# Reordering the input projection and adaLN tiles of layer 0, and GpSimd's small loads

**Trace summary.** One profiled execution on the slowest core, in us unless ns is written; L12 is line 12 of the kernel. 1 busy time (PEld: TensorE's weight loads), 2 busy tenths in 40 slices (PEclk: granted clock), 3 DMA queues, 4 the chain that ended last, 5 costly groups with the idle time before them and its releaser, 6 DMA issues.

```text
span 1533.1 us, 22377 instructions
## 1 busy us (share of the span) xinstructions
PE 1389.4 (91%) x9007; PEld 687.2 (45%) x9065; DVE 591.3 (39%) x1308; ACT 326.1 (21%) x618; POOL 105.9 (7%) x158
## 2 busy tenths in 40 slices
PE   4799798889999999889899988897999999998994
PEld 1345556434444444344444445473454444443441
DVE  1125625323333343333446255353334334333333
ACT  1101422112212122121310334211122122211222
POOL 3400000000000000000221053100000000000002
PEclk9999989999999999999999999999999999999997
DMA  9997653699999999999995445729999999999993
GB/s 323 364 340 250 246 219 138 284 385 419 419 405 418 411 419 419 399 406 382 387 292 187 148 165 179 285 114 371 387 419 417 411 419 404 419 402 411 419 416 125
DMA packets 106247, 514.53 MB, mean 336 GB/s; under 512 B 9577, under 2 KB 10772, under 8 KB 56096
## 3 DMA queue, kind: packets, MB, share of 16 engines
q1 hardware_dynamic: 100112, 498.03, 82.0%
q0 software_dynamic: 6032, 15.06, 3.0%
HBM read 507.68 MB, written 2.24 MB: 333 GB/s over the span
## 4 chain that ended last, share of the span: by engine, by line
PE 68%; DMA 20%; DVE 5%; ACT 3%; issue 2%; SPq 2%; POOL 0%; DVEq 0%; ACTq 0%
PE bank L1127 25%; DMA big<-in_w_up_dram 17%; PE bank L742 10%; PE bank L1150 7%; PE bank L1115 6%; PE bank L1159 5%; PE bank L730 4%; DMA big<-in_w_in_attn_dram 2%; PE bank L1071 2%; PE bank L757 2%; DMA big<-in_w_ada_dram 1%; SPq L507 1%; PE bank L1080 1%; PE bank L710 1%; ACT big L1361 1%
## 5 line engine op out<-in xcount | busy, mean ns | idle before, releaser
L1127 PE MATMUL bank<-big 128*32 128x512 f32 (+2 forms) x2304 | 407.7, 614 | 52.0 <-DMA big<-in_w_up_dram 50.3
L1127 PEld LDWEIGHTS bank<-big 128*32 128x32 f32 (+2 forms) x2304 | 137.4, 128 | 317.0 <-issue 317.0
L1150 PE MATMUL bank<-big 128*32 128x512 f32 (+1 forms) x1152 | 204.4, 597 | 0.0
L742 PE MATMUL bank<-big,hT 128*128 128x512 f32 (+1 forms) x416 | 177.1, 586 | 8.1 <-DMA big<-in_w_in_attn_dram 5.2
L1115 PEld LDWEIGHTS bank<-onehot,big 128*128 128x128 bf16 x2688 | 151.2, 98 | 44.4 <-issue 44.4
L1115 PE MATMUL bank<-onehot,big 128*128 128x128 bf16 x2688 | 168.4, 219 | 0.0
L1422 ACT ACTIVATE big<-bank,sl 128x512 bf16<-128x512 f32 x108 | 74.2, 687 | 348.0 <-PE bank L1150 348.0
L1863 DVE TENSOR_TENSOR big<-big,bank 128x256 f32<-128x256 f32 x56 | 23.6, 421 | 318.7 <-ACT big L1414 318.7
L1159 PE MATMUL bank<-big,back 128*128 128x512 bf16 x594 | 137.3, 379 | 3.1 <-issue 0.3
L1889 DVE SCALAR_TENSOR_TENSOR xn<-bank,sl,big 128x512 f32<-128x512 f32 x108 | 81.1, 751 | 128.1 <-ACT big L1422 128.1
L742 PEld LDWEIGHTS bank<-big,hT 128*128 128x128 f32 x416 | 79.8, 193 | 103.9 <-issue 96.9
(11 more groups left out here) (314 smaller groups left out, 1068.4 us busy)
## 6 DMA issues: line engine op xcount, KB each, us to landing
big<-in_w_gate_dram SPq DMA_DIRECT2D x128, 1024.0 KB, 11.5
big<-in_w_up_dram SPq DMA_DIRECT2D x128, 1024.0 KB, 13.7
big<-in_w_down_dram SPq DMA_DIRECT2D x128, 1024.0 KB, 14.1
big<-in_w_ada_dram SPq DMA_DIRECT2D x23, 2048.0 KB, 11.9
big<-in_w_in_rec_dram SPq DMA_DIRECT2D x8, 2048.0 KB, 11.7
big<-in_w_in_attn_dram SPq DMA_DIRECT2D x4, 2048.0 KB, 16.4
big<-in_w_out_attn_dram SPq DMA_DIRECT2D x2, 2048.0 KB, 11.1
big<-in_w_out_rec_dram SPq DMA_DIRECT2D x2, 2048.0 KB, 12.0
```

The costliest lines, as they stand in the source:

```text
L742: mm = pe.matmul(bk[:, 0:w.shape[2]], hT[:, c, g * P:(g + 1) * P], w[:, c, :], start=(c == 0), stop=(c == KC - 1))
L1127: mm = pe.matmul(gub[r, :], hg[:, b, c, r], gu_slot[RING[l][(n0 + q) % U]][:, :, c, :], start=(c == 0), stop=(c == KC - 1))
L1150: mm = pe.matmul(yb[half][r, :], hsT[:, f, r], d_slot[(n0 + q) % U][:, f, half * 512:(half + 1) * 512], start=(f == 0), stop=(f == 1))
```

**Timings so far.**

| what | value |
|---|---|
| median of three runs | 1536.05 us (1535.72, 1536.05, 1536.11) |
| profiled execution, span from first to last instruction | 1533.1 us (no other time is recorded for it) |
| TensorE busy, whole span | 1389.4 us, 91% |
| VectorE / ScalarE / GpSimd busy | 591.3 / 326.1 / 105.9 us |
| loads through SyncE's queue | 498.03 MB, 82.0% of 16 engines |
| loads through GpSimd's queue | 15.06 MB, 3.0% of 16 engines |
| highest rate in a 38 us slice | 419 GB/s |
| first 2 MB tiles, issue to landing | 11.9 us (w_ada, median), 16.4 us (w_in_attn, median) |
| TensorE in 41 to 56.5 us | busy 15.50 us, granted clock 0.89 |
| TensorE in 60.5 to 65.68 us | busy 0.02 us |
| TensorE in 81.3 to 122 us | busy 40.70 us, granted clock 1.00 |

**Reference program.**

```python
def adaln(cvec, w, b):                       # w: 1024 x 6144
    m = jax.nn.silu(cvec) @ w + b
    return jnp.split(m[:, None, :], N_MOD, axis=-1)

sh1, sc1, g1, sh2, sc2, g2 = adaln(c, w_ada[l], b_ada[l])
h = modulate(rmsnorm(xs, norm_mix[l]), sh1, sc1)
q_a, k_a, v_a, q_b, k_b, v_b = split_cols(h @ w_in, ATTN_SPLITS)   # w_in: 1024 x 2304
...  # attention (rotary angles on the latent q_a, k_a; a bias table for q_b, k_b)
xs = xs + g1 * out
xs = xs + g2 * ffn(l, modulate(rmsnorm(xs, norm_ffn[l]), sh2, sc2))
```

**Modification.** In `MID` the projection tiles 1 to 4 each move to an earlier place: tile 1 ahead of `ada` 4 and 5, tile 2 right behind these, tile 3 behind `ada` 7, and tile 4 behind `ada` 9. The loads follow the same order. At the end `nab` comes ahead of the four last gates. Of GpSimd's twelve loads of gains and biases three stay at the start, under a semaphore of their own, and nine follow the rows for the gates; all loads behind these (masks, router weights, bias table, caches) wait until projection tile 1 has been taken out of its banks.

```diff
--- before.py
+++ after.py
@@ -151,10 +151,10 @@
     stages = []
 
     PRE = [("ada", 0), ("ada", 1), ("mod", 0), ("ada", 2), ("ada", 3), ("mod", 1)]
-    MID = [("in", 0), ("filt", 0), ("ada", 4), ("ada", 5), ("in", 1)] + [("gate", i) for i in range(4)]
-    MID += [("filt", 1), ("ada", 6), ("ada", 7), ("in", 2), ("mod", 2), ("filt", 2), ("ada", 8), ("ada", 9)]
-    MID += [("in", 3), ("mod", 3), ("filtw", 0), ("filtw", 1), ("ada", 10), ("ada", 11), ("in", 4)]
-    MID += [("gate", i) for i in range(4, 8)] + [("nab", 0), ("nab", 1), ("spec", 0), ("spec", 1), ("spec", 2)]
+    MID = [("in", 0), ("filt", 0), ("in", 1), ("ada", 4), ("ada", 5), ("in", 2)] + [("gate", i) for i in range(4)]
+    MID += [("filt", 1), ("ada", 6), ("ada", 7), ("in", 3), ("mod", 2), ("filt", 2), ("ada", 8), ("ada", 9)]
+    MID += [("in", 4), ("mod", 3), ("filtw", 0), ("filtw", 1), ("ada", 10), ("ada", 11)]
+    MID += [("nab", 0), ("nab", 1)] + [("gate", i) for i in range(4, 8)] + [("spec", 0), ("spec", 1), ("spec", 2)]
 
 
     UNITS = [(0, True, hk, 0, 4) for hk in range(2)] + [(0, False, r, 0, 4) for r in range(2)]
@@ -345,7 +345,7 @@
         cst0_in, cst_in, cst2_in = sem("cst0_in"), sem("cst_in"), sem("cst2_in")
         ada3_in = sem("ada3_in")
         x_in = sem("x_in")
-        small_in, gain_in = sem("small_in"), sem("gain_in")
+        small_in, gain_in, gain0_in = sem("small_in"), sem("gain_in"), sem("gain0_in")
         cvec_in = sem("cvec_in")
         brow_in, bkeep_in = sem("brow_in"), sem("bkeep_in")
         wt_in = [sem(f"wt_in{s}") for s in range(4)]
@@ -577,11 +577,17 @@
 
             pool.memset(cT[:, :, :], 0.0).then_inc(c_ready, 1)
             pool.memset(gsave[:, :], 0.0).then_inc(row_zero, 1)
-            for i, (w, l) in enumerate([("norm_mix", 0), ("norm_mix", 1), ("norm_ffn", 0), ("norm_ffn", 1)]):
-                pool.dma_start(gain[:, i, :], A[w][l].rearrange("(p c) -> p c", c=KC)).then_inc(gain_in, 16)
-            for l in range(2):
-                for i, v in enumerate((0, 1, 3, 4)):
-                    pool.dma_start(bmod[:, l, i, :], A["b_ada"][l, v * D:(v + 1) * D].rearrange("(p c) -> p c", c=KC)).then_inc(gain_in, 16)
+            def load_gain(i, s):
+                w, l = ("norm_mix", "norm_ffn")[i // 2], i % 2
+                pool.dma_start(gain[:, i, :], A[w][l].rearrange("(p c) -> p c", c=KC)).then_inc(s, 16)
+
+            def load_bias(l, i, s):
+                v = (0, 1, 3, 4)[i]
+                pool.dma_start(bmod[:, l, i, :], A["b_ada"][l, v * D:(v + 1) * D].rearrange("(p c) -> p c", c=KC)).then_inc(s, 16)
+
+            load_gain(0, gain0_in)
+            load_bias(0, 0, gain0_in)
+            load_bias(0, 1, gain0_in)
             pool.dma_start(fw1, A["filt_w1"][0]).then_inc(filt_in, 16)
             pool.dma_start(fw2, A["filt_w2"][0]).then_inc(filt_in, 16)
             pool.dma_start(fw3, A["filt_w3"][0]).then_inc(filt_in, 16)
@@ -596,6 +602,12 @@
                 for half in range(2):
                     r, c = 2 * ROWS * i + ROWS * half, v * D + half * 512
                     pool.dma_start(gsave[r:r + G, :], A["b_ada"][1, c:c + 512].unsqueeze(0).to_broadcast([G, 512])).then_inc(bkeep_in, 16)
+            for i in range(1, 4):
+                load_gain(i, gain_in)
+            for l in range(2):
+                for i in range(2 * (1 - l), 4):
+                    load_bias(l, i, gain_in)
+            drained(pool, J["in", 1, 0] + 1)
             pool.dma_start(lmask[:, :], A["lmask"]).then_inc(small_in, 16)
             pool.dma_start(sink[:, :], row(A["sink_a"][0], 8)).then_inc(small_in, 16)
             for l in range(2):
@@ -1563,7 +1575,10 @@
                     bk = take(dve, j + h)
                     src = bk[:, :].rearrange("p (c q r) -> p c r q", c=4, q=NT)[:, :, 0:G, :]
                     dve.tensor_reduce(mod[:, l, i, 4 * h:4 * h + 4, :], src, AX, ALU.add).then_inc(ev_done, 1)
-                dve.wait_ge(gain_in, 16 * 12)
+                if (i, l) in ((0, 0), (1, 0)):
+                    dve.wait_ge(gain0_in, 16 * 3)
+                else:
+                    dve.wait_ge(gain_in, 16 * 9)
                 drained(dve, j + 1)
                 m = mod[:, l, i, :, :]
                 link(dve.scalar_tensor_tensor(out=m, in0=m, scalar=float(i % 2), in1=bmod[:, l, i, :].unsqueeze(2).to_broadcast([P, KC, G]),
```

**After the run.** Run time went up by 0.61%.

| | before | after |
|---|---|---|
| median of six runs | 1536.66 us | 1547.83 us |
| lowest and highest | 1535.72, 1541.34 us | 1544.93, 1554.92 us |
| profiled execution: its own time / its span | not recorded / 1533.1 us | 1547.89 / 1545.9 us |
| TensorE busy, whole span | 1389.4 us | 1398.8 us |
| loads through SyncE's / GpSimd's queue | 498.03 / 15.06 MB | 498.03 / 15.06 MB |

The kernel became slower: ratio 1.0061, 95% interval 1.0043 to 1.0078, some 9.4 us (the two medians lie 11.2 us apart, but single executions of either kernel spread over 6 to 10 us). The same bytes are loaded. A single span is no measure of an effect this size: the kernel of experiment 1, without GpSimd's wait, starts attention 2.5 us before the old one in its profiled execution and still has a span 4.4 us longer, 1537.5 us against 1533.1. The time at which an event of layer 0 occurs is the better reading.

What follows compares the result with a forecast made beforehand. Loads were taken to bound the kernel's front up to 65.7 us, TensorE what follows. Gains of 3.4 us (left of 6.9) and 0.5, less 0.5 lost, gave 3.4 us: 1532.6 us, range 1529.6 to 1536.0.

Steps and rivals of the forecast that it cites:

- the pause before tile 1: TensorE before and in projection tile 1: 5.16 us of waiting and 1.7 us of low clock go, 6.9 us.
- VectorE's uncovered tail: After adaLN 11: rotary work no longer hidden by the last projection tile; attention copies begin at 140.0, 3.4 us left.
- 0.5 us at the start: At the start: nine of twelve small loads leave the stretch where adaLN 1 is awaited, some 0.5 us gained.
- tile 3 lands near 96, about when it is wanted: 0 to 2 us lost: From near 71 us: GpSimd's delayed loads, 4.7 us, join 7.5 MB of queued loads, 19 us; 0 to 2 us lost.
- strongest adverse case: Delayed loads share queues worse, tile 3 5 us late, 1.7 us low clock, tail stays: near 1539.3 us; chance of slower 0.08.

Runs made afterwards that it cites:

- experiment 1: The changed kernel without GpSimd's wait for projection tile 1, so its later small loads go out near 46 us again; 1535.92 us, ratio 0.998 to the kernel before.

**Why the prediction was wrong.**

**The main cause.** The kernel became slower because GpSimd's 26 small loads (1.7 MB), which the change holds back until projection tile 1 is done, are issued from 71 to 86 us, beside the loads of adaLN 6 and 7 and of projection tile 3. In 71 to 86 us SyncE's queue moved 3.46 MB; with GpSimd's wait taken out of the changed kernel, and nothing else altered, it moved 5.17 MB, tile 3 began at 96.1 us instead of 105.7, the kernel took 1535.92 us (0.998 of the time before, 0.9965 to 0.9994), and the loss was gone. As the changed kernel stands, TensorE waits 7.13 us before adaLN 7 and 1.69 us before tile 3, and pays 3.35 us of low clock behind these pauses: 12.2 us, against 6.9 us gained at tile 1.

**Why small loads and tiles meet in such a way.** The traces show both queues sharing the same 16 engines: from 71 to 101 us GpSimd's queue held 24.9% and 29.4% of them in the two halves, and SyncE's had 72.1% and 74.7%. Without GpSimd's wait SyncE's queue had 94.9% in 71 to 86 us. The Trainium skill, "DMA: Bandwidth & Descriptors", section "Queues, rings and completion order", states that each engine goes round-robin between its queues, packet by packet; by that, a queue of small loads gets its turns however little it carries. The traces agree: with the bias table alone held back, tile 3 came 6.1 us later, some 4.7 us of it for the table's 0.5 MB and 1.4 us for the second bias row for the gates (0.5 MB), which came to pass ahead of the late tile. The same page, section "Bandwidth", calls transfers under 64 KB descriptor-dominated. The traces agree in direction: the table's loads are of 32 KB each and cost about 9 us per MB (4.7 us for 0.52 MB), the ten others, seven of them of 64 KB or more, about 3.3 (3.9 us for 1.18 MB). These are estimates.

Bytes alone explain the larger part. Up to the start of tile 3 both queues moved 11.36 MB in the changed kernel and 9.09 MB in the one without the wait. The 2.3 MB between them are 5.9 us at 387 GB/s, the rate of the latter in 86 to 96 us; the other 3.8 of the 9.6 us are a lower rate, 327 GB/s on average against 363.

**Right: the pause before tile 1.** The forecast was that 5.16 us of waiting and 1.7 us of low clock go. Both did; tile 1 ran directly behind tile 0, in 14.00 us. The order need not have changed for that: with GpSimd's part alone on the old order the pause before tile 1 was gone too, and came back as 4.01 and 1.92 us before tiles 2 and 3 (1537.49 us, 1.0 of the time before).

**Right: VectorE's uncovered tail.** It was said that the rotary work, no longer hidden behind the last projection tile, gives 3.5 of 6.9 us back. It gave back 3.8 us: TensorE's spectra end 5.0 us later than before, VectorE's copies begin 8.8 us later. With the old end of the list on the kernel without the wait the copies began 2.8 us earlier though TensorE's spectra ended 1.0 us later. In the medians (1535.92 and 1535.4 us) this isn't resolved. With the small loads out of the way the forecast of this part was near: the copies began at 140.85 us where it had put 140.0.

**Not shown: 0.5 us at the start.** Tile 0 began at 40.16 us against 40.92, but in six other kernels' executions, five of them with the same early loads in the same order and one with the old tile order, it began anywhere from 39.55 to 41.96. The term is within that spread.

**The step that failed: "tile 3 lands near 96, about when it is wanted: 0 to 2 us lost".** The step said that the tiles, 7.5 MB, take 19 us from 71 us on, and GpSimd's loads 4.7 us. In place of 0.5 us (0 to 2) the runs showed 8.8 us of waiting and 3.35 us of low clock. Both terms were too small. (71 + 19 + 4.7 also gives 94.7 us, not the 96 that was written.)

The tiles alone, without small loads, took until 96.06 us, 6 us longer. In that time SyncE's queue moved 9.07 MB: some 1.5 MB, all beyond the 7.6 up to tile 3, belong to adaLN 8, issued at 87.89 us behind tile 3 and moved in part before it was complete, 3.9 us at 387 GB/s. Some 1.6 us went at the start, where the queue began from empty. So the slack was nil before the small loads came (0.83 us of waiting without them), and all that they cost fell on TensorE.

The small loads had been priced by their share of the engines in a 16 us window. Before the change GpSimd's queue had run on for another 9 us behind that window, at 24.5%, 2.2 us more. In the new place tile 3 came 9.9 us later (from the start of tile 0), some 1.4 of them for the bias row that passed ahead of it. The strongest adverse case had named exactly this mechanism, with 5 us and 1539.3 us; it was given a small chance and half of its size.

**What the wait threw away.** In the changed kernel the DMA engines moved nothing from 64.5 to 70 us, since adaLN 6 may only be loaded when tile 1 is done. GpSimd's wait ends at the same event, so the small loads left this empty stretch unused and started together with the tiles. Without the wait both queues moved 323 GB/s in these 5.5 us.

**What remains open.** The event times account for 8.8 us of the 9.4. Why the bias table costs more than its share of the engines, about 4.7 us for 3.5, isn't settled: size, row length and number of loads weren't varied one by one, and these prices rest on one execution each. Leaving the small loads early is better than delaying them, but it wasn't tried to spread them over the later stretch singly.

**What to carry to other kernels.**

A load that is moved out of the way must be moved to where the queues are idle, not merely to where its data is not yet wanted: look up who will be in the queue at the new time, and whether that load has slack. Here the idle stretch was just ahead of the new place, and the event that released the small loads released the tiles too. Holding back a batch of small loads turned one pause of 5 us into two of 9 us in all, and in each of the three later places tried (from 71, 75 and 112 us on) they hit some tile. Price a batch by the whole stretch it occupies and by what the large queue moved beside it, not by its bytes alone, and count in what else slips ahead of a tile once it is late. And when the last large job of a stage is moved forward, ask which engine had been working under its cover.

**What the runs showed of the hardware that was not expected.**

- While small loads start beside a full queue of tiles, the rate can fall far below that of the tiles alone. In 75 to 79 us the changed kernel moved 1.02 MB, 255 GB/s, with GpSimd's queue holding the engines 43.5% of the time for a quarter of the bytes; the kernel without the wait moved 1.52 MB, 379 GB/s, in the same 4 us. The changed kernel's row for this stretch:

```profile
DMA packets 530, 1.02 MB, mean 255 GB/s; under 512 B 83, under 2 KB 83, under 8 KB 530
## 3 DMA queue, kind: packets, MB, share of 16 engines
q1 hardware_dynamic: 371, 0.76, 56.8%
q0 software_dynamic: 159, 0.26, 43.5%
```

- A queue that has run empty takes time to get going. With only tiles in it, the kernel without the wait issued adaLN 6 at 70.39 us and moved 0.23 MB from 71 to 73 us, 117 GB/s; from 73 to 75 us it was 371 GB/s.
- A load that was issued earlier isn't done first in full: some 1.5 MB of adaLN 8 moved before tile 3, issued 14 us ahead of it on the same queue, had landed (9.07 MB moved from 71 to 96.06 us, where the loads up to tile 3 are 7.6 MB).
- A long wait of TensorE costs more than itself, a short one doesn't: tile 3 took 15.63 us behind 7.13 and 1.69 us of waiting, 14.00 us behind 0.83 us, and with GpSimd's part alone on the old order 14.00 us behind 1.92 us.
